# Memory rows on ScalarE's DMA queue, first slabs in halves, and ln0's rows laid elsewhere, in a decoder step on eight cores

### What does this kernel compute?

```python
xp = layer_norm(x_prompt, ln0_w, ln0_b)
xs = layer_norm(x_sample, ln0_w, ln0_b)
mkv = (mem_prompt @ w_mem_kv[l]).reshape(bp, MEM_LEN, 2, MX_HEADS, MX_HEAD_DIM)
...
proj = x @ lw['w_in']
sq, sk, sv, hq, hf, hi, hg, mq, gl = jnp.split(proj, IN_OFFSETS, axis=-1)
...   # o_sw: window attention, o_h: gated recurrence, o_m: attention into the memory
mix = (g[:, :, 0] * (o_sw @ lw['w_up_sw'])
       + g[:, :, 1] * (o_h @ lw['w_up_hg'])
       + g[:, :, 2] * (o_m @ lw['w_up_mx']))
h = layer_norm(ALPHA * x + mix @ lw['w_o'], lw['ln1_w'], lw['ln1_b'])
ff_gate, ff_up = jnp.split(h @ lw['w_ffn_in'], 2, axis=-1)
y = layer_norm(ALPHA * h + (jax.nn.silu(ff_gate) * ff_up) @ lw['w_ffn_out'], lw['ln2_w'], lw['ln2_b'])
```

### Which lines change?

Memory rows are loaded in two pieces of 512 KB, by ACT's DMA queue, where SyncE's queue issued six pieces between the parts of slabs 0 and 1. Slabs 0 and 1 are loaded in halves (slab 0 in quarters before), slabs 2 and 3 whole (halves before); the splits keep their parts. The core's own rows are loaded behind slab 1, not slab 0. The weight and bias rows of ln0 get places of their own (over the decayed queries and keys, and over the two states), are loaded behind the evictions of `kv`, and are applied behind the first half of the projections; the wait of `pre_k` for them goes, and the sample's recurrent state is loaded by GpSimd after them. `kv` comes ahead of `hi`. Two more matmuls warm up TensorE; several steps stand elsewhere in `AFTER` and `MOVED`.

```diff
@@ -49,7 +49,7 @@
 
 def chunk_list():
 
-    chunks = [("memK", 2), ("memV", 2), ("sq", 2), ("hi", 2), ("kv", 1), ("hq", 2), ("mq", 2), ("hg", 2),
+    chunks = [("memK", 2), ("memV", 2), ("sq", 2), ("kv", 1), ("hi", 2), ("hq", 2), ("mq", 2), ("hg", 2),
               ("gate_sw0", 2), ("hf", 2), ("gate_sw1", 2), ("gate_mx0", 2), ("gate_mx1", 2), ("up_sw0", 1),
               ("up_sw1", 1), ("up_mx0", 1), ("up_mx1", 1), ("gate_hg0", 2), ("gate_hg1", 2), ("up_hg0", 1),
               ("up_hg1", 1)]
@@ -64,45 +64,43 @@
 
 
 
-MORE_FROM = [12, 21, 22, 34]
-WARM_UP = 5
+MORE_FROM = [12, 21, 22, 38]
+WARM_UP = 7
 PREV_AFTER = {1: [0], 2: [1], 4: [2, 3]}
-LATE_AT = [12, 9, 8, 10]
-FILLERS = [0, 0, 15, 6]
-OWN_AFTER = 0
+LATE_AT = [9, 11, 8]
+FILLERS = [0, 0, 21, 6]
+OWN_AFTER = 1
 
 
 AFTER = {
-    "memK": [[("std", 4, 5), ("stats", "own"), ("inv", 4, 5), ("norm", "own")], [("ev", "memK"), ("stats", 0),
+    "memK": [[("ev", "memK"), ("std", 4, 5), ("stats", "own"), ("inv", 4, 5), ("norm", "own")], [("stats", 0),
               ("stats", 1)]],
-    "memV": [[("filler", 3), ("inv", 0, 2), ("std", 0, 2), ("xT", "own")], []],
-    "sq": [[("norm", 0)], [("ev", "memV"), ("ev", "sq")]],
-    "hi": [[("stats", 2), ("xT", 0), ("ev", "kv")], [("turn", "sq"), ("norm", 1)]],
-    "kv": [[("stats", 3), ("kv_prev",), ("ev", "hi"), ("pre_v", 0), ("inv", 2, 4), ("std", 2, 4),
-            ("turn", "kv"), ("norm", 2)]],
-    "hq": [[("xT", 1), ("ev", "hq"), ("sw_scores",)], [("xT", 2), ("pre_v", 1)]],
-    "mq": [[("norm", 3), ("ev", "mq"), ("turn", "hq"), ("sw_norm",)], [("pre_v", 2), ("turn", "mq"),
-            ("sw_probs",), ("xT", 3)]],
-    "hg": [[("mx_scores",), ("sw_values",)], [("mx_norm",), ("pre_v", 3)]],
-    "gate_sw0": [[("mx_probs",)], [("ev", "gate_sw0"), ("filler", 0), ("ev", "hg"), ("mx_values",)]],
-    "hf": [[], [("ev", "hf"), ("turn", "hf"), ("x0_rows",)]],
-    "gate_sw1": [[("pre_f", 0), ("pre_g", 0), ("pairs", 0)], [("pre_f", 1), ("level", 0), ("pre_g", 1),
-                  ("ev", "gate_sw1")]],
-    "gate_mx0": [[("pre_k", 0), ("pairs", 1)], [("pre_f", 2), ("pairs", 2), ("pre_g", 2), ("pre_k", 1),
-                  ("level", 1), ("level", 2)]],
-    "gate_mx1": [[], [("level", 3), ("ev", "gate_mx0"), ("ev", "gate_mx1"), ("pre_f", 3), ("pre_state", 0),
+    "memV": [[("inv", 0, 2), ("xT", "own"), ("filler", 3), ("norm", 0), ("std", 0, 2)], []],
+    "sq": [[], [("stats", 2), ("ev", "sq"), ("ev", "memV")]],
+    "kv": [[("xT", 0), ("std", 2, 4), ("ev", "kv"), ("norm", 1), ("turn", "sq"), ("stats", 3), ("inv", 2, 4)]],
+    "hi": [[], [("kv_prev",), ("pre_v", 0), ("turn", "kv"), ("xT", 1), ("norm", 2), ("ev", "hi")]],
+    "hq": [[("ev", "hq"), ("sw_scores",)], [("sw_norm",), ("xT", 2), ("pre_v", 1)]],
+    "mq": [[("ev", "mq"), ("turn", "hq"), ("norm", 3)], [("pre_v", 2), ("turn", "mq"), ("sw_probs",), ("xT", 3)]],
+    "hg": [[("mx_scores",)], [("x0_rows",), ("mx_norm",), ("sw_values",), ("pre_v", 3)]],
+    "gate_sw0": [[("mx_probs",)], []],
+    "hf": [[("mx_values",)], [("ev", "hg"), ("pre_f", 0), ("ev", "hf"), ("turn", "hf")]],
+    "gate_sw1": [[("pre_g", 0), ("pairs", 0), ("ev", "gate_sw0")], [("level", 0), ("pre_f", 1), ("filler", 0)]],
+    "gate_mx0": [[("pairs", 1), ("pre_k", 0), ("pre_g", 1)], [("pre_f", 2), ("pre_k", 1), ("pairs", 2),
+                  ("ev", "gate_sw1"), ("pre_g", 2), ("level", 1), ("level", 2)]],
+    "gate_mx1": [[], [("level", 3), ("pre_f", 3), ("ev", "gate_mx1"), ("ev", "gate_mx0"), ("pre_state", 0),
                   ("pre_k", 2)]],
-    "up_sw0": [[("pre_g", 3), ("pre_state", 1), ("pairs", 3), ("pre_k", 3), ("ev", "up_sw0"), ("pairs", 4),
-                ("root", 0)]],
-    "up_sw1": [[("level", 4), ("level", 5)]],
-    "up_mx0": [[("pre_state", 2), ("pairs", 5), ("ev", "up_sw1"), ("level", 6), ("ev", "up_mx0")]],
-    "up_mx1": [[("pairs", 6), ("pre_state", 3)]],
-    "gate_hg0": [[("ev", "up_mx1"), ("hg_out",), ("turn_keys",), ("hg_norm",)], []],
-    "gate_hg1": [[("turn_hg",)], [("ev", "gate_hg1"), ("root", 1), ("ev", "gate_hg0")]],
-    "up_hg0": [[("filler", 1), ("ev", "up_hg0")]],
+    "up_sw0": [[("pre_g", 3), ("pre_state", 1), ("pairs", 3), ("level", 4), ("pairs", 4), ("pre_k", 3),
+                ("root", 0), ("ev", "up_sw0")]],
+    "up_sw1": [[("pairs", 5), ("level", 5)]],
+    "up_mx0": [[]],
+    "up_mx1": [[("pairs", 6), ("ev", "up_sw1"), ("pre_state", 2), ("ev", "up_mx0"), ("pre_state", 3),
+                ("ev", "up_mx1")]],
+    "gate_hg0": [[("hg_out",), ("turn_keys",), ("level", 6)], [("hg_norm",)]],
+    "gate_hg1": [[("turn_hg",)], [("root", 1)]],
+    "up_hg0": [[("ev", "gate_hg0"), ("ev", "up_hg0")]],
     "up_hg1": [[("mix", 0), ("ev", "up_hg1"), ("states",)]],
-    "o": [[("mix", 1), ("new_states",)], [], [("ev", "o0"), ("ev", "o1")], [("ev", "o2"), ("filler", 2),
-           ("ln1",), ("rest", 40), ("ln1_end",)]],
+    "o": [[("mix", 1), ("new_states",)], [("ev", "o0")], [], [("ev", "o1"), ("filler", 1), ("ev", "gate_hg1"),
+           ("ev", "o2"), ("filler", 2), ("ln1",), ("rest", 40), ("ln1_end",)]],
...
-    "out": [[("hid", 10), ("root", 2)], [], [], [], [], [], [("ev", "out0")], [], [], [("ev", "out1")], [
+    "out": [[("root", 2), ("hid", 10)], [], [], [], [], [], [("ev", "out0")], [], [], [("ev", "out1")], [
              ("ev", "out2")]],
 }
 
@@ -137,6 +135,7 @@
 
 NRAW, NHI = 5, 4
 PARTS = {0: 4, 1: 2, 2: 2, 3: 2}
+LOADS = {0: 2, 1: 2}
 MEM_PARTS = [[0], [1], [2], [3], [4, 5], [6, 7]]
 
 
@@ -184,18 +183,11 @@
     "act": {
         ("split", 32): ("split", 31),
         ("ev", "gate_hg1"): ("split", 35),
-        ("hid", 10): ("root", 2),
-        ("split", 27): ("pre_f", 3),
-        ("turn_hg",): ("split", 34),
-        ("split", 28): ("pre_k", 3),
-        ("hid", 2): ("mm", "ff4", 0),
-        ("ev", "gate_hg0"): ("rest", 35),
+        ("split", 28): ("pre_g", 3),
+        ("split", 27): ("ev", "gate_mx0"),
     },
     "dve": {
-        ("rest", 63): ("ev", "ff10"),
-        ("hid", 8): ("rest", 63),
-        ("rest", 13): ("norm", 3),
-        ("hg_norm",): ("rest", 32),
+        ("x0_rows",): ("split", 14),
     },
     "pool": {},
 }
@@ -382,8 +374,11 @@
         VP = [sb(f"hg_prev_v{i}", [P, 512]) for i in range(2)]
         GT["hg1"] = sb("gate_rows_hg1", [T, 512], F32, vp0 + 2048)
         VP += [sb(f"hg_prev_v{2 + i}", [P, 512], F32, xs0 + 2048 * i) for i in range(2)]
+        eq0 = place["at"]
         EQ = [sb(f"decayed_q{i}", [P, 4, T]) for i in range(2)]
         EK = [sb(f"decayed_k{i}", [P, 4, T]) for i in range(2)]
+        W0 = sb("ln0_w_rows", [T, D], F32, eq0)
+        assert eq0 + 4096 <= place["at"]
         AS = sb("pairs", [T, 4, T])
         LN0 = sb("ln0_wb", [P, 2 * KT])
         LBIN = sb("lower_in", [P, 8])
@@ -404,8 +399,10 @@
         assert row * 4 + 64 <= 8192
         KD = [sb(f"prev_k{i}", [P, 512], F32, roww0 + 2048 * i) for i in range(2)]
         PKT = [sb(f"prev_k_rows{i}", [P, 4, P], F32, roww0 + 4096 + 2048 * i) for i in range(2)]
+        sp0 = place["at"]
         SP = sb("state_prev", [P, 4, P])
         SS = sb("state_sample", [P, 4, P])
+        B0 = sb("ln0_b_rows", [T, D], F32, sp0)
         F = sb("decay_in", [P, 4, T])
         R = sb("decay_out", [P, 4, T])
         HK = sb("hg_k", [P, 4, T])
@@ -457,7 +454,7 @@
         BANK = [ctx.enter_context(nc.psum_tensor(f"bank{i}", [P, 512], F32)) for i in range(8)]
 
         raw_in = [sem(f"raw_in{i}") for i in range(NRAW + len(MORE_FROM))]
-        part_in = {(u, p): sem(f"part_in{u}_{p}") for u, n in PARTS.items() for p in range(n - 1)}
+        part_in = {(u, p): sem(f"part_in{u}_{p}") for u, n in LOADS.items() for p in range(n - 1)}
         bank_full = [sem(f"bank_full{i}") for i in range(8)]
         bank_free = [sem(f"bank_free{i}") for i in range(8)]
         w_hi, w_lo, slab_used = sem("w_hi"), sem("w_lo"), sem("slab_used")
@@ -472,7 +469,7 @@
             "hT_lo", "silu", "hid_rows", "hid_hi", "hid_lo", "stored", "mem_stored", "y_stored", "new_state",
             "h_norm", "state_tiles", "y_norm", "tail", "x_stat", "x_std", "ho_sum", "ho_std", "pairs_zero", "o_free")}
         x_ready = {t: sem(f"x_ready_{t}") for t in ["own", *range(len(PREV))]}
-        mem_in = [sem(f"mem_in{i}") for i in range(len(MEM_PARTS))]
+        mem_in = [sem(f"mem_in{i}") for i in range(2)]
         prev_in = [sem(f"prev_in{t}") for t in range(len(PREV))]
 
         block = ctx.enter_context(nc.Block())
@@ -506,10 +503,11 @@
 
         def raw_ready(eng, u, p=None):
 
-            if p is None or p == PARTS[u] - 1:
+            load = None if p is None else p * LOADS.get(u, 1) // PARTS[u]
+            if load is None or load == LOADS.get(u, 1) - 1:
                 eng.wait_ge(raw_in[SLOT[u]], 16 * FILL[u])
             else:
-                eng.wait_ge(part_in[u, p], 16)
+                eng.wait_ge(part_in[u, load], 16)
 
         def n_split(u, p=None):
 
@@ -912,7 +910,6 @@
```

(37 more changed lines are left out.)

### What did one profiled run look like?

One profiled execution on the slowest core, in us unless ns is written; L12 is line 12 of the kernel. 1 busy time (PEld: TensorE's weight loads), 2 busy tenths in 40 slices (PEclk: granted clock), 3 DMA queues, 4 the chain that ended last, 5 costly groups with the idle time before them and its releaser, 6 DMA issues.

```text
span 330.6 us, 4409 instructions; the slowest of 8 cores (326.9 to 330.6 us)
## 1 busy us (share of the span) xinstructions
PE 306.7 (93%) x1674; PEld 221.9 (67%) x1674; DVE 249.1 (75%) x279; ACT 204.4 (62%) x262; POOL 32.3 (10%) x56
## 2 busy tenths in 40 slices
PE   7759979998999999999999999898899999999991
PEld 2758846976684685888787656687566666666891
DVE  1446879197484677199686979899999999999955
ACT  2435789467966764345658658371968586789600
POOL 3000001100001013306308100011000000000000
PEclk9779999999999999999999999999999999999998
DMA  5999999585153549967299999978999999999301
GB/s 79 231 274 344 311 336 312 172 328 208 30 226 127 207 175 246 326 263 255 91 332 319 322 277 320 329 271 293 262 315 327 345 349 345 340 353 342 149 0 36
DMA packets 15561, 84.03 MB, mean 254 GB/s; under 512 B 1967, under 2 KB 3613, under 8 KB 6836
## 3 DMA queue, kind: packets, MB, share of 16 engines
q1 hardware_dynamic: 14356, 81.05, 73.8%
q0 software_dynamic: 1040, 2.64, 3.0%
q10 hardware_dynamic: 144, 0.07, 0.1%
HBM read 82.72 MB, written 1.15 MB: 254 GB/s over the span
## 4 chain that ended last, share of the span: by engine, by line
PE 77%; DMA 7%; SPq 6%; ACT 4%; DVE 4%; issue 2%; DVEq 0%; ACTq 0%
PE bank L559 22%; PE bank L561 22%; PE bank L560 22%; DMA w_raw<-in_weights 7%; SPq L940 4%; ACT w_hi L1057 2%; DVE w_lo L1356 1%; PE bank L863 1%; PE bank L751 1%; PE bank L651 1%; SPq L948 1%; PE bank L672 1%; ACT prev_x L1111 1%; SPq L936 1%; PE bank L893 1%
## 5 line engine op out<-in xcount | busy, mean ns | idle before, releaser
L1356 DVE TENSOR_TENSOR w_lo<-w_raw,w_hi 128x2048 fp32r<-128x2048 f32 (+2 forms) x78 | 164.6, 2130 | 40.4 <-ACT w_hi L1057 39.4
L1057 ACT ACTIVATE w_hi<-w_raw 128x2048 fp32r<-128x2048 f32 (+2 forms) x78 | 137.1, 1782 | 30.0 <-DMA w_raw<-in_weights 15.0
L559 PE MATMUL bank<-w_hi,own_lo 128*72 128x512 f32 (+1 forms) x104 | 41.0, 394 | 2.5 <-DVE own_lo L1396 1.4
L561 PE MATMUL bank<-w_hi,own_hi 128*72 128x512 f32 (+1 forms) x104 | 40.1, 386 | 0.0
L560 PE MATMUL bank<-w_lo,own_hi 128*72 128x512 f32 (+1 forms) x104 | 39.9, 384 | 0.0
L559 PE MATMUL bank<-w_hi,h_lo 128*72 128x512 f32 x88 | 35.1, 399 | 1.8 <-issue 1.6
L561 PE MATMUL bank<-w_hi,h_hi 128*72 128x512 f32 x88 | 34.7, 394 | 0.0
L560 PE MATMUL bank<-w_lo,h_hi 128*72 128x512 f32 x88 | 34.7, 394 | 0.0
L559 PEld LDWEIGHTS bank<-w_hi,own_lo 128*72 128x72 f32 x104 | 14.7, 141 | 10.7 <-issue 3.4
L559 PE MATMUL bank<-w_hi,hidden_lo 128*72 128x256 f32 (+1 forms) x66 | 21.0, 319 | 0.0
L561 PE MATMUL bank<-w_hi,hidden_hi 128*72 128x256 f32 (+1 forms) x66 | 21.0, 318 | 0.0
(11 more groups left out here) (296 smaller groups left out, 554.9 us busy)
## 6 DMA issues: line engine op xcount, KB each, us to landing
w_raw<-in_weights SPq DMA_DIRECT2D x68, 1024.0 KB, 8.5
w_raw<-in_weights SPq DMA_DIRECT2D x6, 512.0 KB, 13.4
prev_rows<-in_x_prev SPq DMA_DIRECT2D x3, 512.0 KB, 14.2
w_raw<-in_weights SPq DMA_DIRECT2D x4, 256.0 KB, 8.5
ln_w_rows<-in_ln_w POOLq DMA_DIRECT2D x3, 288.0 KB, 10.2
ln_b_rows<-in_ln_b POOLq DMA_DIRECT2D x3, 288.0 KB, 12.6
mem_raw<-in_mem_T SPq DMA_DIRECT2D x4, 128.0 KB, 7.3
mem_raw<-in_mem_T SPq DMA_DIRECT2D x2, 256.0 KB, 9.4
```

Source lines behind the costliest of these rows:

```text
L559: pe.matmul(out, al, bh, start=start, stop=False, skip_group_check=True)
L561: return pe.matmul(out, ah, bh, start=False, stop=stop, skip_group_check=True)
L1057: return act.activation(dst, src, ACT.Copy)
L1356: dve.tensor_tensor(WL[SLOT[u]][:, k, :], RAW[SLOT[u]][:, k, :], f32(WH[HI[u]][:, k, :]), ALU.subtract).then_inc(w_lo, 1)
```

### How long did it take before?

| | |
|---|---|
| median of 3 runs | 333.1 us (331.16 to 342.86) |
| the profiled execution's own time | 332.41 us |
| its span on the slowest core | 330.6 us (cores 326.9 to 330.6) |
| PE busy | 306.7 us (93%) |
| DVE busy | 249.1 us (75%) |
| ACT busy | 204.4 us (62%) |
| POOL (GpSimd) busy | 32.3 us (10%) |
| moved by DMA | 84.03 MB, mean 254 GB/s |

### What was predicted before the run?

TensorE bounds the kernel after about 50 us, the weight stream its opening; 3.8 us from faster windows, 0.9 from own rows and less lower clock put the opening 5 us shorter, reordered steps plus or minus 1.5: 327.8 us, range 322.5 to 332.5.

### What happened to the run time?

The edit saved 0.57% of the run time.

The changed kernel takes 330.7 us (median of 20 runs) against 332.78 us for the kernel before (20 runs on the same chip). The ratio is 0.9943, 95% interval 0.9929 to 0.9957: about 1.9 us faster. Ratios here leave disturbed runs out, so they are not always the quotient of the medians that stand beside them.

A forecast was written before the change was run, and what follows sets the result against it.

The forecast's parts named there:

- the reordered steps: Later in the kernel, steps standing elsewhere in the order: taken as plus or minus 1.5 us.
- the supply's gain: Opening: faster weight stream worth 3.8 us, plus some 0.9 us for slab 1 from the own rows.
- faster windows of the weight stream: Opening, three slow windows at about 260, 310 and 330 GB/s: 1.3 MB more, worth 3.8 us at 343 GB/s.
- The 0.9 us for the own rows: Opening: 0.29 MB of own rows stand behind slab 1, which gains some 0.9 us more.
- The lower clock: Opening, TensorE at 20 to 25 us: a shorter wait takes less of the lower clock (0.66); no separate size given.
- TensorE's wait of 3.7 us: Opening: TensorE waits 3.7 us for slab 1's second half, split at 22.0 us; this wait was to get shorter.
- its only way to slower: Opening: first matmul needs a megabyte, starts some 3 us later; reordered evictions add a wait; about 336 us; slower 0.06.
- The two later estimates: Opening, DMA supply: about 310 GB/s at 10 to 15 us and 330 at 20 to 25 us.

### Why the prediction had the direction right and the size wrong

The prediction was 5 us off a TensorE-bound kernel, all from the opening, with the reordered steps at plus or minus 1.5 us: 327.8 us. The kernel became 1.9 us faster, to 330.7 us.

**The main cause of the gain is the new loads, and they act on the opening.** With the loads alone put into the kernel before, its ratio was 0.9916 (0.9888 to 0.9943), no less of a gain than the full change's 0.9943 (0.9929 to 0.9957). With the loads alone taken out of the changed kernel, it was slower than before, ratio 1.0042 (1.0018 to 1.0066). On average over the cores the change starts the first projection at 38.95 us instead of 41.58. That the weight stream sets the opening, and that TensorE carries what is won there to the end, was right.

**The step that failed is the size of the supply's gain: the weights that set the opening came 3.2 us earlier and not some 4.7, and the opening got 2.6 us shorter and not 5.** The prediction added 3.8 us for faster windows of the weight stream, 0.9 us for the core's own rows that now stand behind slab 1, and the rest for TensorE's clock. The weights come in slabs of 1 MB, and slabs 0 to 3 feed the memory stage. In the changed kernel TensorE still waits for slab 2 on seven of the eight cores, 0.5 to 1.9 us, until 23.4 to 28.3 us, and on no core for slab 3; on three cores a wait of 0.4 to 0.9 us for the own rows' low part follows, just ahead of the first projection. ACT starts to split slab 2 within 0.03 us of its landing on every core, so this wait is one for the DMA.

- Slab 2 is complete at 22.97 us instead of 26.14, mean of the cores: 3.2 us earlier. The first projection starts 15.7 to 16.1 us behind that in all six runs with the new loads, mean of the cores; from the first product on it takes 27.1 to 29.3 us. Before the change it started 15.4 us behind slab 2, so some 0.5 us of the 3.2 is not kept. Where it goes wasn't isolated. Two things bear on it: before the change slab 2's first half was there at 24.87 us, so the half that TensorE needs first came only 1.9 us earlier; and on four cores slab 1, and not slab 2, was the last slab that TensorE waited for.
- The 0.9 us for the own rows does not show. Slab 1 is complete at 17.89 us instead of 20.37, 2.5 us earlier, less than slab 2, and in the load queue the own rows still stand ahead of slab 2, the last slab that TensorE waits for.
- The lower clock did end: the granted clock at 20 to 25 us was 1.00 on every core, after 0.76 in the mean, and TensorE's waits between the first product and the first projection fell from 5.4 to 1.7 us.
- The prediction took TensorE's wait of 3.7 us on the slowest core as one for slab 1's second half. TensorE went on at 21.84 us, before ACT began to split that half at 22.03 us: it had waited for the first half.

The first product, which now needs two pieces of 512 KB instead of 128 and 256 KB, starts at 11.64 us instead of 9.40. The prediction named this delay only as its way to slower, and it came. It makes the stage from there to the first projection 4.86 us shorter, close to the 5 us of the prediction, but that is chance: the opening counts from the start, 4.86 - 2.24 = 2.6 us. On the seven cores that wait for slab 2 behind it, an earlier first product alone would have made this wait longer and left the first projection where it was. That is read from the timelines, as no run moved the first product alone. With a first piece of half the size it came 0.2 us earlier, slab 2 came 2.0 us later and the first projection 1.8 us later, at a ratio of 0.9989.

**Of the windows that make up the supply's gain, one missed and others were left out.** At 5 to 10 us the prediction estimated 260 GB/s, from 149 on the slowest core. Averaged over the cores the window carries 211 GB/s, after 205 before, with the engines just as busy (0.95 on the slowest core). The two later estimates were met or passed: 319 GB/s at 10 to 15 us (310 estimated), 392 at 20 to 25 us (330 estimated). Of the windows that were left alone, the first 5 us gained (118 GB/s instead of 53), and 15 to 20 us lost (315 instead of 351). Up to 25 us that makes 1.1 MB more and not 1.3; at the 343 GB/s of the feed-forward part it is worth 3.2 us, which agrees with slab 2's landing. What holds the window at 5 to 10 us down stays open. Smaller first pieces did not mend it: with them it carried 199 GB/s, and the first 5 us 72 instead of 118. The Trainium skill, "DMA: Bandwidth & Descriptors", section "Bandwidth", advises transfers of 1 MiB and more; the direction agrees with the 72 against 118 GB/s.

**The reordered steps came to nearly nothing, as assumed, but by two large terms that happen to cancel.** From the first projection to the last up-projections the changed kernel gains 3.1 us, mean of the cores. 1.3 us of it lies between the turns of the memory probabilities and the recurrence's first pairs, on every core alike (31.5 us instead of 32.8 where the clock stayed up); a wait of 0.68 us for the eviction of the `hf` rows is gone there. Another 0.6 us in that stretch is TensorE's clock, which fell there on 5 of 8 cores in the profiled run before and on 2 of 8 after, and that varies by execution. The rest of the middle wasn't isolated. The late stages give 2.65 us back, and both causes are shown:

- 21 filler matmuls instead of 15 hold TensorE until 0.8 us after the second part of the normalized rows is there. With 15 again, the stretch from the output projection to the feed-forward part took 4.34 us instead of 5.68, and the feed-forward part stayed at 95.73 us.
- ACT copies the turned recurrence output ahead of a slab's split and idles 2.92 us for it, so the gate evictions come late and TensorE waits 1.11 us. With the copy behind that split again (and 15 fillers), the stretch took 8.09 us instead of 9.40, and the kernel 328.07 us, ratio 0.9835 (0.9790 to 0.9880).

Moving the evictions themselves ahead of a split was no cure: TensorE then waited 1.84 us for DVE, whose merge of the branch stands behind the split's low part, and the kernel took 335.09 us.

### What carries over to other kernels?

When a supply-bound opening gets larger pieces, find the piece that the compute engine waits for last, and count by how much earlier it will be complete, with all that is loaded ahead of it: here slab 2, 3.2 us, for an opening 2.6 us shorter. What is moved behind an earlier piece, but still ahead of that one, gains nothing more there. A filler or a step in an in-order list has to be measured again whenever the work around it moves: 6 surplus filler matmuls cost 1.3 us, and one line of ACT's order as much. Compare stage lengths on all cores, since the slowest core of two runs need not be the same one.

### What did the runs show of the hardware?

TensorE's clock also fell without any wait. On core 6 of the kernel before, matmuls that stream 64 and 8 columns stand back to back ahead of 119.2 us; the windows by stretch:

```profile
116.00:118.00 2.00, 2.00 (x20) 2.00 (x19) 2.00 (x2) 0.94 (x2) 0.00 (x0) 1.00 0.53 176
118.00:120.00 2.00, 2.00 (x15) 1.73 (x14) 1.23 (x3) 0.61 (x2) 0.35 (x1) 0.78 0.00 0
120.00:122.00 2.00, 2.00 (x6) 1.13 (x5) 0.73 (x2) 2.00 (x2) 2.00 (x7) 0.50 0.73 197
```

```profile
118.73 0.62 PE L850 MATMUL bank<-mem_pT_sample,sample_mem_v 128*128 128x8 f32 x4
119.20 0.68 PE L559 MATMUL bank<-w_hi,own_lo 128*72 128x512 f32 x1
119.68 0.63 PE L560 MATMUL bank<-w_lo,own_hi 128*72 128x512 f32 x1
```

PE is busy throughout, and yet the 512-column matmuls behind them run at 0.50 of the clock, the 1.2 GHz level: the next starts 0.48 us later, against some 0.23 us at 1.00. Such a stretch cost about 1.6 us (34.4 instead of 32.8 us for the stage). It struck 5 of 8 cores in the profiled run before the change, 2 of 8 after it, and 3 of 8 with the loads alone, and between 1 and 6 of 8 in the other runs, so it varies by core and execution.

The switch of ACT's function table took 1.28 us, and from the end of the split ahead of it (195.81 + 1.91 = 197.72 us) to the start of the eviction behind it (199.03 us) 1.31 us passed. The Trainium skill, "ScalarE: Activation LUTs", section "What ACT_TABLE_LOAD costs", gives about 1283 ns for the load, which agrees, and about 1380 ns more for a drain, which this trace doesn't show; the measurement decides here.
